# Squares of two norms: wider sum products in attention, pair sums on GpSimd ahead of TensorE in the final norm

## What was changed

The attention sum becomes four matmuls of 2 x 128 columns instead of eight of 128. For the passes 0, 1 and 2 of the final norm GpSimd adds FQ tiles c and c+1 into c, for c = 0, 2, 4, 6, each after both squares are there, and TensorE then sums four tiles; it does so at the place where it summed eight. The two passes of 256 tokens keep their eight matmuls.

```diff
--- before.py
+++ after.py
@@ -410,6 +410,7 @@
 
 
 FIN = [(0, 0, G), (1, 0, G), (2, 0, G), (3, 0, G // 2), (3, G // 2, G // 2)]
+FOLDED = 3
 FFN_ORDER = [_ffn_order(t) for t in range(3)]
 FFN_BASE = [0, 24, 46]
 
@@ -748,9 +749,8 @@
     def att_sum(hp):
         pe.wait_ge(*PS[3].take(("att", hp)))
         pe.wait_ge(*P.en[1].full(("aq", hp)))
-        for b in range(2):
-            for hh in range(4):
-                mm = pe.matmul(M.PS[3][:, b * 128:(b + 1) * 128], lhsT=ONES, rhs=M.AQ[:, b, hh * 128:(hh + 1) * 128], start=hh == 0, stop=hh == 3)
+        for hh in range(4):
+            mm = pe.matmul(M.PS[3][:, 0:256].rearrange("p (a b) -> p a b", a=2), lhsT=ONES, rhs=M.AQ[:, :, hh * 128:(hh + 1) * 128], start=hh == 0, stop=hh == 3)
         mm.then_inc(*T["pe_att"].tick())
         PS[3].fill(("att", hp), T["pe_att"])
         P.en[1].back(("aq", hp), T["pe_att"])
@@ -919,6 +919,16 @@
         if p == len(FIN) - 1:
             done(wkey)
 
+    def fin_pairs(p):
+
+        for c in range(0, 8, 2):
+            pe.wait_ge(*P.fq[c].full((p, "pair", c)))
+            if c == 0:
+                pe.wait_ge(*PS[3].take(("fin", p)))
+            pe.matmul(M.PS[3][:, :], lhsT=ONES, rhs=M.FQ[c][:, :], start=c == 0, stop=c == 6).then_inc(*T["pe_sum"].tick())
+            P.fq[c].back((p, c), T["pe_sum"])
+        PS[3].fill(("fin", p), T["pe_sum"])
+
     def fin_sums(p, cs):
         n = FIN[p][2]
         for c in cs:
@@ -960,7 +970,9 @@
     for p in range(len(FIN)):
         for m in range(8):
             fin_down(p, m)
-            if p >= 1 and m == 1:
+            if 1 <= p <= FOLDED and m == 1:
+                fin_pairs(p - 1)
+            if p > FOLDED and m == 1:
                 fin_sums(p - 1, range(8))
             if p == last and m >= 3:
                 fin_sums(p, [m - 3])
@@ -1838,6 +1850,15 @@
             pool.tensor_tensor(out=M.MQ[:, 2 * k:2 * k + 2, :], in0=M.MEMX[:, 2 * k:2 * k + 2, :], in1=M.MEMX[:, 2 * k:2 * k + 2, :],
                                op=ALU.mult).then_inc(*T["pool_sq"].tick("mem"))
 
+    def fin_fold(p):
+
+        for c in range(0, 8, 2):
+            pool.wait_ge(*P.fq[c].full((p, c)))
+            pool.wait_ge(*P.fq[c + 1].full((p, c + 1)))
+            pool.tensor_tensor(out=M.FQ[c][:, :], in0=M.FQ[c][:, :], in1=M.FQ[c + 1][:, :], op=ALU.add).then_inc(*T["pool_sq"].tick())
+            P.fq[c].fill((p, "pair", c), T["pool_sq"])
+            P.fq[c + 1].back((p, c + 1), T["pool_sq"])
+
     def half(hi):
         a, b, c, d = 2 * hi, 2 * hi + 1, 2 * hi - 2, 2 * hi - 1
         lst = ring_units(hi)
@@ -1883,6 +1904,8 @@
     for v in range(6, len(FFN_UNITS)):
         s = slot_of(("ffn", v))
         load(("ffn", v), None if v >= NSLOT else "a" if s in ASLOT else "b")
+    for p in range(FOLDED):
+        fin_fold(p)
 
 
 def sp_program(nc, M, P):
```

## The computation

```python
att = rms_norm(sliding_window_sink_attention(q_a, k_a, v_a, sinks), att_out_gain)   # 512 wide
rec = hgrn2_chunkwise(...)                                                          # 4 heads of 128
x = x + concat([att, rec]) @ w_out
x = x + cross_attention(rms_norm(x), rms_norm(mem)) @ w_xo
gate, up = split(rms_norm(x, norm_ffn) @ w_gate_up)       # 2816 hidden columns
x = x + (silu(gate) * up) @ w_down
y = rms_norm(x, norm_final)        # x * rsqrt(mean(x*x, last axis) + 1e-6) * gain
```

## Baseline

| | |
|---|---|
| measured time, median of 3 | 969.29 us |
| span of the profiled execution, slowest core | 967.7 us (cores 964.6 to 967.7) |
| TensorE busy | 921.7 us (95%), granted clock 0.9 or more of full speed in 39 of 40 slices |
| VectorE, ScalarE, GpSimd busy | 501.0, 422.6, 153.3 us |
| attention's sum, 128-column matmuls (L753) | x64, 219 ns each |
| final norm's sum, 512 columns (L928) | x24, 379 ns each, 5.7 us busy |
| final norm's sum, 256 columns (L928) | x16, 272 ns each, 3.2 us busy, 2.2 us idle before |
| VectorE, scaling of 512 columns (L1794) | x24, 745 ns each |
| VectorE, addition of 512 columns (L1785) | x24, 689 ns each |
| ScalarE, square of 512 columns (L1331) | x24, 629 ns each |
| chain of waits from 915 us on | L916 51.6%, DVE L1794 17.8%, L928 11.0%, issue 6.0%, DVE L1785 5.3% |

### One profiled run, no edit

One profiled execution on the slowest core, in us unless ns is written; L12 is line 12 of the kernel. 1 busy time (PEld: TensorE's weight loads), 2 busy tenths in 40 slices (PEclk: granted clock), 3 DMA queues, 4 the chain that ended last, 5 costly groups with the idle time before them and its releaser, 6 DMA issues.

```text
span 967.7 us, 17121 instructions; the slowest of 8 cores (964.6 to 967.7 us)
## 1 busy us (share of the span) xinstructions
PE 921.7 (95%) x5216; PEld 448.7 (46%) x5216; DVE 501.0 (52%) x909; ACT 422.6 (44%) x739; POOL 153.3 (16%) x311
## 2 busy tenths in 40 slices
PE   4898999999999989999999999999999999999995
PEld 1444565455456434444444444444444444444444
DVE  4368678597676877677773222442222342222377
ACT  4678877877778654554651111001111001111343
POOL 5123333223223231000020000000000000000000
PEclk9999999999999999999999999999999999999998
DMA  8995498564562895200256221312122221000036
GB/s 166 188 205 138 66 141 256 83 88 101 116 88 37 118 170 76 39 2 1 44 74 101 45 40 27 51 28 41 24 44 44 41 38 21 1 0 1 1 122 227
DMA packets 41557, 74.87 MB, mean 77 GB/s; under 512 B 3968, under 2 KB 9856, under 8 KB 41344
## 3 DMA queue, kind: packets, MB, share of 16 engines
q0 software_dynamic: 25488, 45.82, 32.0%
q1 hardware_dynamic: 15984, 27.96, 9.3%
HBM read 109.48 MB, written 9.44 MB: 123 GB/s over the span
## 4 chain that ended last, share of the span: by engine, by line
PE 83%; DMA 6%; DVE 5%; issue 3%; ACT 2%; SPq 1%; DVEq 0%; POOL 0%; ACTq 0%; POOLq 0%
PE PS L946 31%; PE PS L522 15%; PE PS L468 10%; PE PS L826 5%; PE PS L612 5%; PE PS L916 4%; PE PS L481 3%; DMA X<-xT 3%; DVE H L1354 2%; DMA W<-wu 1%; PE PS L716 1%; DMA XVT<-kvs 1%; DVE X L1794 1%; PE PS L555 1%; PE PS L734 1%
## 5 line engine op out<-in xcount | busy, mean ns | idle before, releaser
L946 PE MATMUL PS<-HTF,W 128*128 128x512 bf16 x1408 | 304.9, 379 | 0.7 <-DVE HTF L1354 0.7
L946 PEld LDWEIGHTS PS<-HTF,W 128*128 128x128 bf16 x1408 | 137.7, 98 | 167.2 <-issue 1.4
L1319 ACT ACTIVATE GS<-PS 128x512 f32<-128x512 f32 x88 | 52.5, 597 | 345.2 <-PE PS L946 345.2
L1815 POOL DMA_DIRECT2D W<-wu x174 | 93.2, 546 | 554.3 <-PE PS L946 186.6
L1765 DVE TENSOR_TENSOR HID<-PS,GS 128x512 bf16<-128x512 f32 x88 | 60.9, 692 | 230.2 <-PE PS L946 229.2
L468 PE MATMUL PS<-H,W 128*128 128x512 bf16 x576 | 137.5, 382 | 6.6 <-DVE H L1354 5.4
L522 PE MATMUL PS<-HID,W 128*128 128x512 bf16 x480 | 103.9, 379 | 0.0
L1441 DVE TENSOR_TENSOR X<-PS,X 128x512 f32<-128x512 f32 x96 | 66.0, 690 | 72.2 <-PE PS L522 59.2
L468 PEld LDWEIGHTS PS<-H,W 128*128 128x128 bf16 x576 | 53.6, 98 | 69.0 <-issue 15.3
L522 PEld LDWEIGHTS PS<-HID,W 128*128 128x128 bf16 x480 | 47.0, 98 | 56.6
L1824 POOL TENSOR_SCALAR SGB<-ST,LG 128x128 bf16<-128x128 f32 x112 | 46.0, 411 | 96.2 <-DVE ST L1477 86.4
(11 more groups left out here) (145 smaller groups left out, 1047.4 us busy)
## 6 DMA issues: line engine op xcount, KB each, us to landing
W<-wu POOLq DMA_DIRECT2D x158, 256.0 KB, 5.9
X<-xT SPq DMA_DIRECT2D x12, 1024.0 KB, 13.0
yT<-X SPq DMA_DIRECT2D x6, 1024.0 KB, 4.4
W<-wu POOLq DMA_DIRECT2D x16, 224.0 KB, 3.4
X<-xT SPq DMA_DIRECT2D x8, 256.0 KB, 8.1
yT<-X SPq DMA_DIRECT2D x8, 256.0 KB, 2.2
T<-pos SPq DMA_DIRECT2D x4, 256.0 KB, 6.1
MEMX<-memT SPq DMA_DIRECT2D x1, 1024.0 KB, 37.7
```

The lines of the kernel that those rows point to most:

```text
L946: mm = pe.matmul(M.PS[pb][:, :], lhsT=w[:, c * 128:(c + 1) * 128], rhs=M.HTF[g][:, c, :], start=c == 0, stop=c == 7)
L1319: act.activation(out=M.GS[pair % 2][:, :], in_=M.PS[pa][:, :], func=AF.Silu).then_inc(*T["act_gate"].tick())
L1815: pool.dma_start(out=dst, in_=M.wu[unit_of(key), :, 0:n]).then_inc(*T["w%d" % s].tick())
```

## Timing with the edit

Change in run time: +0.29%.

The changed kernel takes 971.97 us (median of 6 runs, 971.50 to 972.48) against 969.12 us for the kernel before. The ratio is 1.0029, interval 1.0017 to 1.0040. One of the six runs of the kernel before took 1019.46 us in a slower state, as did a few of the later ones; the times given are medians of all runs, the ratios are of the fast runs alone (the fast five of the kernel before have a median of 968.95 us). Core 5 is the slowest in both profiles, so the traces of that core stand side by side. L928 is the same sum, now of four tiles; L1343, L1797 and L1806 are the square, the addition and the scaling (before: L1331, L1785 and L1794); L1858 is GpSimd's addition.

The account below looks back on a forecast made before the run. TensorE, 95% busy, was taken to bound the kernel until the last output tiles. From 969.3 us, 0.2 for attention and 0.2 for the final norm were taken off, giving 968.9 us, range 967.8 to 970.4.

Parts of the forecast that it names:

- attention gives next to nothing: Attention sums: four matmuls of 256 columns should take 0.43 us against 0.45, at most 0.2 us gained in eight sums.
- the first group gains four matmuls: Final norm, pass 0: the last pair is there in time, so all 0.87 us of TensorE is gained.
- the length of the path from the last square to its matmul: Final norm: the last pair comes one GpSimd addition later, about 1.12 us.
- VectorE's scalings were taken as unchanged: Later passes, from output tile 4: two scalings on VectorE of 0.745 us each per tile.
- a wait of 0.5 us there: Final norm, pass 1: last pair ready at about 930.1, TensorE waits some 0.5 us, gain so far 1.2 us.
- 0.2 us of gain left after the third group: Final norm, pass 2: of 2.6 us of matmuls, 0.2 us stay as gain where VectorE's chain to the end begins.
- VectorE's time per output tile: Later passes, from output tile 4: addition and two scalings take 2.18 us against TensorE's 1.5 us, so VectorE falls behind.
- The case named for the other side: Pass 2: a GpSimd addition of 2 us delays it by 1.4 us, giving 970.6 us; slower by over 0.2% had 0.07.

## Review

### Why the prediction was wrong

The prediction was 968.9 us, 967.8 to 970.4, and within 0.2% with a chance of 0.88; the kernel took 971.97 us against 969.12, 0.29% slower.

**Main cause.** TensorE has to wait until GpSimd has added the last pair of squares. In the sums of the second and third group of 512 tokens it now stands idle for 1.60 and 2.99 us. Before, it had no wait in the second sum and less than 0.1 us in the third, whose eight matmuls took 1.97 us against 1.89 without a wait:

```profile
942.20 1.97 PE L928 MATMUL PS<-FQ,CB 128*128 128x512 bf16 x8
```

With the last two of the eight squares summed by TensorE directly, and the other three pairs still added by GpSimd, the kernel took 968.99 us, 1.0007 of the kernel before (0.9997 to 1.0016) instead of 1.0029: the loss goes with that one addition per group.

**Right in the main: attention gives next to nothing.** It was forecast that four matmuls of 256 columns take nearly what eight of 128 take, with at most 0.2 us gained in all. One sum took 0.60 us and 0.61. That part alone measured 968.47 us against 968.82, a ratio of 0.9997 (0.9988 to 1.0006): 0.2 us can't be told from nothing there.

**Right: the first group gains four matmuls, 0.87 us.** The last square ended over a microsecond ahead of the sum, so the pair was there in time; 0.86 us were gained on TensorE.

**Wrong: the length of the path from the last square to its matmul.** The forecast entered GpSimd's addition as 1.12 us, taken from a use of it with other types in another place, and nothing for the handoffs. The addition took 1.41 us where it started while a scaling ran on VectorE (a scaling is the last step of the norm, a tile of X times the gain and the norm's factor NR), and 0.15 and 0.14 us went between ScalarE, GpSimd and TensorE. From the end of the third group's last square at 943.26 to its matmul at 944.96 are 1.70 us. Before it was 0.14 us (the square ended at 943.65; the last matmul of the sum ended at 942.20 + 1.97 = 944.17 and lasts 0.38). The path became 1.56 us longer.

**Wrong: VectorE's scalings were taken as unchanged.** Two of them in a row took 1.40 us, and 1.86 and 1.70 us when they started while GpSimd added: 0.46 + 0.30 = 0.76 us more per group, ahead of the last square. The two terms together are 2.32 us. In the third group, with no slack before, the restart of the output tiles moved by 2.31 us. In the second the square had 1.41 us of slack (its matmul started at about 929.88 + 7 x 0.216 = 931.39 and could have gone at 929.84 + 0.14 = 929.98), and 2.32 - 1.41 = 0.91 us is what was measured. The forecast had a wait of 0.5 us there, and 0.2 us of gain left after the third group; measured was a loss of -0.86 + 0.91 + 2.31 = 2.36 us. Of that miss of about 2.6 us the scalings are the larger part, 0.76 us in each of two groups; the path is the smaller, 1.70 us against the 1.12 forecast, 0.58 us in each.

With the additions running at the same times into tiles that nobody reads, and all eight squares summed by TensorE, the kernel took 969.69 us, 1.0005 of the kernel before (0.9996 to 1.0014), and the last part took 0.87 us longer, all of it in the third group. So the drawn-out scalings alone make the smaller part of the loss. In the changed kernel they come on top of a wait that has used up the second group's slack, and count in both groups, 1.52 us as an estimate from the rows above; no run removed them and kept the wait.

The Trainium skill, GPSIMD Engine Reference, section 1 (Specifications), says that GpSimd's SBUF interfaces are shared with VectorE and contend with VectorE instructions that have two SBUF inputs. The trace agrees: two scalings, each reading X and NR from SBUF, went from 1.40 to 1.86 us, and the addition on VectorE, which reads one tile from PSUM and one from SBUF, stayed at 0.68 to 0.69 us while GpSimd was adding too.

**Off, without effect: VectorE's time per output tile.** The forecast added durations to 2.18 us (0.69 + 2 x 0.745). In the trace an instruction on VectorE starts before the one ahead has ended (an addition at 926.45, where the scalings ahead of it end at 926.54), and before the change such tiles follow each other by 1.92 us (scalings at 925.13 and 927.05). VectorE falls behind TensorE's 1.5 us either way, and no term of the sum used the 2.18.

**Missed: TensorE's clock.** After the idle 2.99 us the granted clock fell to 0.50, 1.2 GHz, on five of eight cores, and the next 49 matmuls took 7.2 to 7.4 us instead of 5.8. With twelve matmuls put into that wait, for no other purpose than to fill it, no core lost its clock. The kernel's time, 971.61 us and again 1.0029 of the kernel before, did not show it clear of noise. The Trainium skill, TensorE: Matmul & The Clock Gate, Part 1, describes a clock gate with the two states 1.2 and 2.4 GHz, set by how busy TensorE has been. The trace agrees as to direction: no core fell with the wait filled, and five did with it idle, though three kept the clock through the same wait.

**The case named for the other side** was an addition of 2 us, drawn out by VectorE, that would give 970.6 us. The direction and the place were right, but it let only GpSimd pay for working beside VectorE, and a slower kernel got a chance of 0.07. The addition took 1.41 us; VectorE's own loss and the two handoffs, which it did not have, made up the rest.

### What to carry to other kernels

Matmuls saved by adding ahead on another engine are worth their time only as long as that engine's addition ends before TensorE gets there. Count the path from the last producer to its matmul, with handoffs, against the slack that the timeline shows, group by group. Leave the last tiles to the direct sum: here a matmul costs 0.22 us, and the addition made the path 1.6 us longer. Even so nothing was won here: with the last two squares summed directly the kernel could not be told from the one before (1.0007, interval 0.9997 to 1.0016). Where two engines work beside each other, take their durations from rows in which both run.

### What the runs showed that was not expected

- A scaling with two SBUF inputs on VectorE and a bf16 addition on GpSimd draw each other out: a pair of scalings takes 1.70, 1.86 or 1.92 us instead of 1.40, an addition 1.36 or 1.41 us instead of 1.16. It is the one that starts second that pays. Where scalings started 0.66, 0.49 and 0.71 us before the end of a running addition, they lost 0.46, 0.30 and 0.52 us, about 0.2 less than the overlap each time. The loss is there too when the addition's output is not read at all.
- The same idle time of 2.99 us before the same work brought TensorE's clock down on five cores and left it up on three.
- The time of the slowest core does not follow the trace of the last part closely. With the wait filled by matmuls the stretch from the first of the three sums to the last eight scalings was 1.1 to 1.7 us shorter on five cores and the ratio stayed 1.0029; with the last two squares summed directly it was 0.5 us shorter than before the change, and the ratio was 1.0007. The start of the last part scatters by over 3 us among the cores of one run.
